# Decoder block on eight cores: identity built on chip, parameters merged into the constants, the first x tile in two column halves on two queues

## What was changed

The identity is no longer loaded: GpSimd writes ones and keeps those on the diagonal. The parameters lie behind the constants in one DRAM tensor and one SBUF tile, and come in one transfer. SyncE issues the left half of the last x tile, three weight loads, then the rotary tables; ScalarE issues the right half of the tile and then the constants with the parameters. The second transpose group waits for the right half; VectorE waits for the merged transfer ahead of its first evacuation.

```diff
@@ tiles
-    cst = more("cst", [P, N_CONST])
-    prm = more("prm", [P, N_PARAM])
+    cst = more("cst", [P, N_CONST + N_PARAM])
+    prm = cst[:, N_CONST:]
@@ SyncE
-        sp.dma_start(ident, consts[:, 0:P]).then_inc(ident_in, 16)
-        load_x(WT - 1)
-        sp.dma_start(prm[:, :], params).then_inc(prm_in, 16)
-        for i in range(2):
+        sp.dma_start(xr[:, WT - 1, 0:HD], xw[SEQ - P:SEQ, 0:HD]).then_inc(x_in[WT - 1], 16)
+        for i in range(3):
             load(i)
-        sp.dma_start(cst[:, P:], consts[:, P:]).then_inc(cst_in, 16)
-        load(2)
         sp.dma_start(thin_rope[:, :], rope).then_inc(rope_in, 16)
@@ TensorE
                 b = start(("XT", 2 * tt + part))
+                if part == 1 and tt == WT - 1:
+                    pe.wait_ge(x_right_in, 16)
...
-        pe.wait_ge(ident_in, 16)
+        pe.wait_ge(ident_done, 2)
         window(WT - 1)
@@ ScalarE
+        act.dma_start(xr[:, WT - 1, HD:], xw[SEQ - P:SEQ, HD:]).then_inc(x_right_in, 16)
+        act.dma_start(cst[:, P:], consts).then_inc(cst_in, 16)
+        act.wait_ge(x_right_in, 16)
         squares(WT - 1)
@@ GpSimd
+        pool.memset(ident, 1.0).then_inc(ident_done, 1)
+        pool.wait_ge(ident_done, 1)
+        pool.affine_select(ident, ident, [[-1, P]], ALU.is_equal, 0.0, base=0, channel_multiplier=1).then_inc(ident_done, 1)
         pool.memset(wide_w[:, :, :, :], 0.0).then_inc(zero_done, 1)
         pool.memset(mean512[:, :], 1.0 / (CH * P)).then_inc(pair_done, 1)
-        pool.wait_ge(ident_in, 16)
+        pool.wait_ge(ident_done, 2)
@@ VectorE
-        dve.wait_ge(prm_in, 16)
+        dve.wait_ge(cst_in, 16)
         window(WT - 1)
...
-        dve.wait_ge(ident_in, 16)
+        dve.wait_ge(ident_done, 2)
@@ host
-        "consts": constants(),
-        "params": np.concatenate(params, axis=1),
+        "consts": np.concatenate([constants()] + params, axis=1),
```

More of the change, by code:

```diff
@@ L160, with build @@
     _used[_b[0]] += 1
-def build(nc, xw, weights, table, keys, consts, params, rowp, rope, out):
+def build(nc, xw, weights, table, keys, consts, rowp, rope, out):
     KB = 1024
@@ L299, in build @@
     bank_free = [sem(f"bank_free{i}") for i in range(8)]
-    ident_in, cst_in, prm_in, rope_in, rowp_in, key_in = (sem(f"{n}_in") for n in ("ident", "cst", "prm", "rope", "rowp", "key"))
+    ident_done, cst_in, rope_in, rowp_in, key_in = (sem(n) for n in ("ident_done", "cst_in", "rope_in", "rowp_in", "key_in"))
     x_in = [sem(f"x_in{i}") for i in range(WT)]
+    x_right_in = sem("x_right_in")
     w_in = [sem(f"w_in{i}") for i in range(len(SLOT_KB))]
@@ L1194, in constants @@
     parts = {
-        "ident": np.eye(P), "hmask": (p[:, None] // HALF == np.arange(H)[None, :]),
+        "hmask": (p[:, None] // HALF == np.arange(H)[None, :]),
         "qdecay": decays(np.arange(T)) / 8.0, "causal": (p[:, None] <= np.arange(T)[None, :] + P - T),
@@ L1201, in constants @@
     }
-    return np.concatenate([parts[name] for name, _ in CONSTS], axis=1).astype(np.float32)
+    return np.concatenate([parts[name] for name, _ in CONSTS[1:]], axis=1).astype(np.float32)
 def rotary_tables(core):
@@ L1274 @@
     nc = bacc.Bacc("TRN2", target_bir_lowering=False, num_devices=1)
-    order = ("xw", "weights", "table", "keys", "consts", "params", "rowp", "rope")
+    order = ("xw", "weights", "table", "keys", "consts", "rowp", "rope")
     args = [nc.dram_tensor(name, maps[0][name].shape, F32, kind="ExternalInput").ap() for name in order]
```

## The computation

```
h = rms_norm(x, g_mix)
q, k, v, g_ret, u_val, u_gate, gate_a, gate_b = split(h @ w_in)
a = (silu(g_ret) * group_norm(retention(rot(q), rot(k), v))) @ w_ret
b = silu(layer_norm(conv31(u_val * sigmoid(u_gate)) + dw_b)) @ w_conv + b_conv
x = x + (sigmoid(gate_a) * a + sigmoid(gate_b) * b) @ w_out
hn = rms_norm(x, g_ffn)          # 512 tokens x 1024
# PEER: 8 heads, top 16 of 128 x 128 experts each
s1, i1 = top_k(hn @ w_query . keys_1);  s2, i2 = top_k(hn @ w_query . keys_2)
best, pos = top_k(s1[:, None] + s2[None, :])
e = i1[pos // 16] * 128 + i2[pos % 16]
x = x + sum_k gelu(hn . U[e_k]) * softmax(best)_k * V[e_k]
out = rms_norm(x, g_final)
```

## Where the time went without the edit

| what | value |
|---|---|
| device time, median of 3 | 339.7 us |
| profiled execution | 342.5 us, span 340.7 us (slowest core) |
| busy | PE 278.4 us (82%), DVE 183.7 us (54%), ACT 55.4 us (16%), POOL 74.5 us (22%) |
| spans of the cores | 334.7 to 340.7 us |
| DMA, whole span | 106.95 MB, mean 314 GB/s |
| DMA rate at 2 to 4, 4 to 6, 6 to 8, 8 to 10, 10 to 12 us | 155, 169, 295, 307, 332 GB/s |
| DMA rate at 50 to 100 and 150 to 340 us | 337 and 316 GB/s |
| PE busy at 20 to 50 and 50 to 100 us | 30.00 and 49.86 us |
| granted TensorE clock to 100 us, and at 150 to 340 us | 1.00 and 0.76 of full speed |

### One profiled run, no edit

How to read it: one execution, slowest core, us unless ns; L and a number is a source line. 1 busy time by engine, 2 the same in 40 slices (tenths; PEclk the granted TensorE clock), 3 DMA queues, 4 the chain that set the end, 5 groups by cost and what they waited for, 6 DMA issues and landing times.

```text
span 340.7 us, 4630 instructions; the slowest of 8 cores (334.7 to 340.7 us)
## 1 busy us (share of the span) xinstructions
PE 278.4 (82%) x1614; PEld 133.3 (39%) x1614; DVE 183.7 (54%) x718; ACT 55.4 (16%) x111; POOL 74.5 (22%) x96
## 2 busy tenths in 40 slices
PE   6999999999999874986997699778767767665674
PEld 5998443887355552421333133213211211211211
DVE  1333899942221481289784976796543443443461
ACT  3042122124411231211003100120000000000003
POOL 1000054000200054022341225224224224224100
PEclk9999999999998867566788688667577778789777
DMA  7999999999999969999999999999999999999980
GB/s 164 310 337 320 334 332 347 325 348 334 337 338 333 340 220 274 309 360 284 332 319 334 338 316 334 323 335 329 333 338 338 339 331 329 340 341 336 326 271 32
DMA packets 15922, 106.95 MB, mean 314 GB/s; under 512 B 1782, under 2 KB 2422, under 8 KB 3484
## 3 DMA queue, kind: packets, MB, share of 16 engines
q0 software_dynamic: 9504, 67.11, 59.7%
q1 hardware_dynamic: 6252, 39.42, 35.2%
q10 hardware_dynamic: 144, 0.13, 0.1%
HBM read 106.40 MB, written 0.26 MB: 313 GB/s over the span
## 4 chain that ended last, share of the span: by engine, by line
PE 47%; DMA 31%; DVE 14%; issue 2%; ACT 2%; another core or an unknown queue 2%; SPq 1%; POOL 0%; DVEq 0%; ACTq 0%
DMA rows<-table,idx 27%; PE psum L641 10%; PE psum L412 9%; DVE rows L1151 7%; DMA wslot<-weights 5%; PE psum L506 4%; PE psum L480 4%; PE psum L632 4%; PE psum L427 3%; PE psum L400 3%; DVE picked L1089 2%; PE psum L614 1%; PE psum L533 1%; PE psum L495 1%
## 5 line engine op out<-in xcount | busy, mean ns | idle before, releaser
L1151 DVE SCALAR_TENSOR_TENSOR rows<-rows,psum 128x1024 f32<-128x1024 f32 x64 | 78.1, 1220 | 60.1 <-DMA rows<-table,idx 47.8
L632 PE MATMUL psum<-hsplit,sel 64*128 64x512 f32 x256 | 55.7, 527 | 45.5 <-DVEq L846 44.2
L818 POOL DMA_INDIRECT rows<-table,idx x62 | 58.3, 940 | 156.2 <-PE psum L641 121.1
L641 PE MATMUL psum<-rows,wide_w 128*32 128x512 f32 x512 | 86.0, 806 | 0.0
L632 PEld LDWEIGHTS psum<-hsplit,sel 64*128 64x128 f32 x256 | 24.5, 232 | 95.4 <-DVEq L846 78.6
L641 PEld LDWEIGHTS psum<-rows,wide_w 128*32 128x32 f32 x512 | 16.2, 131 | 44.5 <-issue 36.1
L765 ACT ACTIVATE ge<-dots 128x2 f32<-128x2 f32 (+1 forms) x33 | 6.7, 203 | 157.5 <-DVE rows L1151 153.4
L916 DVE SCALAR_TENSOR_TENSOR cacc<-cpad,prm,cacc 128x64 f32<-128x64 f32 x120 | 30.2, 327 | 0.1
L400 PE MATMUL psum<-xT,wslot 128*128 128x96 f32 (+1 forms) x160 | 18.7, 276 | 0.1
L400 PEld LDWEIGHTS psum<-xT,wslot 128*128 128x128 f32 x160 | 18.2, 192 | 1.4 <-issue 1.2
L412 PE MATMUL psum<-wslot,hnT 128*64 128x256 f32 x128 | 18.5, 450 | 0.1
(11 more groups left out here) (177 smaller groups left out, 233.7 us busy)
## 6 DMA issues: line engine op xcount, KB each, us to landing
wslot<-weights SPq DMA_DIRECT2D x34, 1024.0 KB, 23.1
xr<-xw SPq DMA_DIRECT2D x4, 512.0 KB, 16.0
keyT<-keys SPq DMA_DIRECT2D x1, 1024.0 KB, 14.6
rows<-table,idx POOLq DMA_INDIRECT x62, 17.2
cst<-consts SPq DMA_DIRECT2D x1, 173.0 KB, 12.1
thin_rope<-rope SPq DMA_DIRECT2D x1, 144.0 KB, 15.4
out<-x SPq DMA_DIRECT2D x1, 128.0 KB, 1.8
out<-x ACTq DMA_DIRECT2D x1, 128.0 KB, 2.1
```

The source lines that it names most:

```text
L632: mm = pe.matmul(psum[:, BANK["BC", g][half], :], sel[tok, g % NT, :], hsplit[tok, part, :], start=(part == 0), stop=(part == 1))
L641: mm = pe.matmul(psum[q * 32:(q + 1) * 32, ACC, :], wide_w[:, g % Z_SLOTS, th, NT - 1 - n:NT - 1 - n + T // 2], rows[:, slot, 1, half * HD ...
L818: pool.indirect_dma_start(rows[:, g % G_SLOTS, :, :].rearrange("p a d -> p (a d)"), None, table, bass.IndirectOffsetOnAxis(idx[:, g // SNT ...
L1151: dve.scalar_tensor_tensor(u, u, 1.0, psum[:, b:b + 2, :].rearrange("p b d -> p (b d)"), ALU.mult, ALU.mult, accum_out=dots[:, g:g + 1]).t ...
```

## A guess before measuring

The start was taken as bound by waiting for weights, through the third load landing at 19.1 us, the later part by row gathers; the third tile starting 0.7 to 0.8 us earlier turned 339.7 into 338.9 us, range 337.3 to 340.8.

## On the chip

The edit cost 1.4% of the run time.

The kernel after takes 344.47 us (median of 4 runs, 343.5 to 346.3) against 339.73 us before (4 runs, 339.03 to 340.77): ratio 1.0142, 95% interval 1.0078 to 1.0206. It is slower; 338.9 us were predicted.

The account below looks back on a forecast made before the run.

Parts of the forecast that it names:

- the third tile (the second half of UV) starts 0.7 to 0.8 us earlier: TensorE's start after the third weight load, at 19.1 us before; the rest of the kernel was to move by about as much.
- a sum of product times at full clock: TensorE's own path: Q from about 10.5 to 11 us, then two tiles of 3.8 us, ending at about 18.3 us.
- The landing of the merged transfer: Constants with parameters, 251 KB, behind the half tile of x and beside the weights: estimated at 8.5 to 9.5 us.
- Q's start 2.50 us later instead of 0.4 to 0.9 us earlier: TensorE's first projection, after the evacuation that needs the parameters: forecast from about 10.5 to 11 us, against 11.43 before.
- The strongest way to the other side: Constants wait between 8 KB weight packets: evacuation near 12.5 us, third tile 21.8, kernel 342.4; chance 0.10 for slower by over 0.5%.
- the way forecast: Gain at the start: third weight load issued about 1.4 us earlier, third tile starting 0.7 to 0.8 us earlier.
- The third weight load: Third 1 MB load, issued behind three transfers instead of six: landing at 17.5 to 18.3 us instead of 19.1.
- the third tile to hang on that landing: At the start, the chain of waits runs through the third weight load; TensorE then works without a gap of note.

## Looking back

### Why the prediction was wrong

The change made the kernel slower by 1.42% (344.47 against 339.73 us, interval 0.78 to 2.06%), where 338.9 us, 0.8 us less than before, were forecast. **The main cause is TensorE's clock**: the change leaves TensorE idle for 2.4 to 5.4 us ahead of its first projection (Q, 32 products), and on all eight cores Q then ran wholly or mostly at half speed, in 5.96 to 7.09 us instead of 3.68 to 3.76 us. In the profiled core the granted clock was 0.50 (1.2 GHz) from 12 to 25 us, after a still stand from 8.55 to 13.93 us, and Q took 7.09 instead of 3.76 us. With the change's transfers and waits untouched and 15 instead of 4 warming products in the gap (products whose results nobody uses), the kernel took 339.09 us, ratio to the kernel before 1.0000 (0.9965 to 1.0035). And the kernel before without the four warming products behind its transposes, and otherwise the same, ran Q in 7.06 us on every core and took 343.55 us, ratio 1.0116 (1.0014 to 1.0218). So the low clock under the first projections is needed for the loss and, to within the intervals, enough.

Point by point:

- **That the third tile (the second half of UV) starts 0.7 to 0.8 us earlier was a sum of product times at full clock.** This is the step that failed. The sum took 3.8 us per tile from the timeline and never asked whether a later or longer pause ahead of them would change that figure. It was 7.1 us for Q, and from Q's start to the end of the third tile 16.75 instead of 11.50 us. Of the 7.75 us by which the third tile ended later, 5.25 us are this term.
- **The landing of the merged transfer, estimated at 8.5 to 9.5 us, was 12.3 us in the slowest core** (11.1 us from its issue; the first evacuation began at 10.7 to 12.3 us over the cores). This is the second term that failed; it put Q's start 2.50 us later instead of 0.4 to 0.9 us earlier. The cause is its place, issued at the same time as the first 1 MB weight load on the other queue. The same 251 KB took 5.8 us when issued ahead of the weights, and with that alone moved, the clock still low in six of eight cores, the kernel took 340.66 us, ratio 1.0041 (0.9999 to 1.0083). The parameters alone, 78 KB, still took 9.7 us beside the weights and 5.2 us ahead of them. The Trainium skill, "DMA: Bandwidth & Descriptors", section "Issuing engines are not separate DMA queues", says that transfers started by different engines run on the same 16 DMA engines and interleave. The traces agree: behind a weight load the 173 KB of constants took 12.1 us on SyncE's queue (before) and 13.1 us on ScalarE's.
- **With the clock held, this lateness cost little.** The kernel with late parameters and 15 warming products gave ratio 1.0000, and the one with early parameters and 10 gave 0.9968. Set side by side, though from different comparisons, that is 0.3% or 1.1 us, of the 1.9 us by which Q starts later. Where most cores run Q slowly the same delay looks dearer: the parameters alone gave 1.0135 on ScalarE's queue and 1.0070 ahead of the weights, Q starting 1.15 us apart, but these intervals overlap. So the lateness did its harm mostly through the gap that it made.
- **The strongest way to the other side was named, and its price was little more than half of what happened.** It had the constants delayed by the large packets, evacuation near 12.5 us and 342.4 us in all, 2.7 us more than before where 4.7 us were measured. The evacuation was at 12.3 us, as it said; it too priced the delay as a plain shift and left out the clock. It was given 0.10 as the chance of any slowdown above 0.5%.
- **A second way to the gap was not seen at all: the earlier x.** Issued first and in halves on two queues, the tile is transposed earlier, so the fixed four warming products run out earlier, at 8.5 us instead of 11.1 us (medians over the cores), while the first weights still land near 11 us. The shorter pause also lets the clock be high already: in six of the eight cores the kernel before ran its transposes at the low level (1.94 us) and took 2.45 to 2.99 us for those four warming products, where after the change seven cores took 1.89 to 2.19 us. With the parameters put back ahead of the weights the evacuation began at 6.5 us, and yet seven of eight cores ran Q slowly and the kernel took 341.23 us, ratio 1.0070 (1.0018 to 1.0123). No run takes the halves, the second queue and the missing identity load apart.
- **A gain is there once the clock is held and the parameters come early, but not by the way forecast.** With six more warming products on top of the early parameters the kernel took 337.43 against 338.82 us, ratio 0.9968 (0.9943 to 0.9993), or by the ratio 1.1 us less where 0.8 us were forecast. The third weight load did land 0.8 us earlier (17.8 against 18.6 us, medians, with the change as made), as the prediction said. But the prediction took the third tile to hang on that landing, and the slowest core of the kernel before had waited only 0.3 us for it: with the clock held and the parameters early the third tile ended 0.2 us earlier (22.3 against 22.5 us). Where the rest of the 1.1 us comes from stays open, and that the size of the gain was met is luck.
- **Not all of the delay reaches the end.** The third tile ends 6.9 us later than before and the first gather comes 6.7 us later (127.9 against 121.2 us; medians over the cores), the kernel only 4.7 us. The slowest cores show a granted clock of 1.00 instead of 0.81 from 100 to 130 us and 0.83 instead of 0.71 from 130 to 200 us, so part of it may come back there; no run takes that apart, and it stays open.

The Trainium skill, "TensorE: Matmul & The Clock Gate", section "HAM oscillation — how this bites in real kernels", tells of matmuls that start at the low clock each time after a wait for DMA. Here the same happens once, at the start of Q or up to 1.3 us into it (in core 0, where Q starts at 12.69 us, the granted clock was 0.99 from 12 to 14 us and 0.50 from 16 to 20 us), and the sum of the prediction had no term for it: 3.76 us at the high level and 7.09 us at the low one for the same 32 products.

### What to carry to other kernels

Warming products are sized to one gap. Whoever moves a transfer at the start, even to an earlier landing, should lay TensorE's timeline ahead of the first real product beside the new landing times and refill the gap: here 11 cheap products more were worth 1.4%. And when a small transfer is merged or moved to a second queue, ask which large load is issued at the same moment: a tensor on which the first evacuation hangs belongs ahead of the weights. And a forecast that counts on an earlier landing should first read how long anything waited for it: here it was 0.3 us.

### What was not expected of the hardware

- The length of the gap alone does not tell whether the clock falls. In the kernel before, one core stood still for 2.05 us ahead of Q and another for 1.43 us, and both ran it in 3.76 us; with the parameters alone on ScalarE's queue a core that stood still for 1.73 us took 6.00 us. In all three the clock was high ahead of the gap: the warming products took 1.89 us in the first two, and the third began Q at full clock (granted 0.88 from 13 to 14 us, 0.50 from 14 to 20 us).
- A granted clock of 1.00 at the start of a trace does not say that the clock is high. In the kernel before without its second warming, cores 1 to 6 show 1.00 from 12 to 20 us and took 7.06 us for Q all the same. Their transposes had taken 1.94 us, against 1.07 and 1.06 us in cores 0 and 7, which alone show 0.50 there: the clock of the six had not yet risen, and the rows show 0.50 only where it had been high and fell. The duration of a known product is the surer sign.
- One issue slot of 0.4 us decides much. The constants, issued at 1.24 us as the second transfer of ScalarE's queue, landed after 6.2 us when SyncE issued its first weight load at 1.71 us; the merged transfer, in the same slot, took 11.1 us when that load was issued at 1.24 us too. Its larger size is little of that, as the 78 KB took 9.7 us there. That the DMA engines serve the two queues row by row would fit, as both have 128 rows, but it was only argued.
